# Branch A's result in chunk order: a contiguous VectorE write against a stepped TensorE read

## The edit

`YA` no longer turns its result into the order of positions: it writes two chunk rows next to one another. The branch product of A reads its columns in the order of positions through a view: 8 elements a chunk row apart (128 or 144 bf16 elements, 256 or 288 bytes), then the next chunk. Buffers, waits and instruction counts stay.

```diff
         def ysrc(i, k, ti):
             c0, w = TILES[ti]
             if i == 0:
                 hf = 0 if ti < 2 else 1
-                return ya[hf][:, k, c0 - C0[hf]:c0 - C0[hf] + w]
+                ks = (c0 - C0[hf]) // 8
+                return ya[hf][:, k].rearrange("p (t k) -> p k t", t=8)[:, ks:ks + w // 8, :]
             return (yb if i == 1 else yc)[:, k, c0:c0 + w]
...
                     dve.wait_ge(ACT, at('act_done', 'th', l, hf, q, oc))
-                    vstt(ya[hf][:, oc].rearrange("p (k t) -> p t k", t=8)[:, 2 * q:2 * q + 2, :],
-                         th[:, 0:2 * nch].rearrange("p (t k) -> p t k", t=2), 1.0,
-                         yq[q % 2][:, oc, 0:2 * nch].rearrange("p (t k) -> p t k", t=2), ALU.add, ALU.mult, 'ya', l, hf, q, oc)
+                    vstt(ya[hf][:, oc, 2 * q * nch:2 * (q + 1) * nch], th[:, 0:2 * nch], 1.0, yq[q % 2][:, oc, 0:2 * nch],
+                         ALU.add, ALU.mult, 'ya', l, hf, q, oc)
```

## What the kernel has to compute

```python
z = jax.nn.gelu(y)                                        # y = Re(C h) + D u, over positions
y_a = z * jax.nn.sigmoid(z @ w_glu + b_glu)               # branch A, 512 channels
...
gates = jax.nn.sigmoid(proj[..., o4:].reshape(nb, t, N_BRANCH, D_MODEL) + p['b_gate'])
merged = (gates[:, :, 0] * (y_a @ p['w_br_ssm'])
          + gates[:, :, 1] * (y_b @ p['w_br_gmlp'])
          + gates[:, :, 2] * (y_c @ p['w_br_pool']))
return merged @ p['w_o'], ...
```

## Where the time went without the edit

| what | value |
|---|---|
| median of 3 runs (range) | 3148.68 us (3148.31 to 3166.12) |
| the profiled execution's own time | 3152.55 us |
| its span on the slowest core | 3151.5 us |
| TensorE busy in matmuls | 2197.7 us (70%) |
| VectorE busy | 1955.6 us (62%) |
| ScalarE busy | 1387.6 us (44%) |
| chain that ended last, by engine | VectorE 41%, TensorE 25%, ScalarE 12%, issue 12%, DMA 8% |
| matmuls of the merge, gate products / branch products | x1920, 418.7 us / x800, 195.1 us |

### Its profile

The page is one execution under the profiler, slowest core; times in us unless marked ns, Lnnn a source line. Parts: engine busy times, 40 slices in busy tenths (PEclk is TensorE's granted clock), DMA queues, the critical chain, the costliest instruction groups (busy, mean ns, idle before and its releaser), DMA issues.

```text
span 3151.5 us, 40547 instructions; the slowest of 8 cores (3137.7 to 3151.5 us)
## 1 busy us (share of the span) xinstructions
PE 2197.7 (70%) x11824; PEld 1104.8 (35%) x11824; DVE 1955.6 (62%) x3890; ACT 1387.6 (44%) x2516; POOL 211.4 (7%) x405
## 2 busy tenths in 40 slices
PE   5355475668968787777775554687897778777686
PEld 2222232224533333433442232333453333343343
DVE  5686756645467754777542866545546775577754
ACT  2223233343375545665452232225337564465543
POOL 0110000000001100000001200000000110000000
PEclk9677687879989998989988766898998999898987
DMA  9232342634248321322226313472524731232202
GB/s 178 30 61 49 62 114 43 144 112 104 46 105 142 52 46 61 68 41 38 57 76 178 62 45 67 114 157 61 104 46 105 142 54 44 63 69 41 34 31 80
DMA packets 149303, 246.18 MB, mean 78 GB/s; under 512 B 28896, under 2 KB 94176, under 8 KB 146400
## 3 DMA queue, kind: packets, MB, share of 16 engines
q0 software_dynamic: 61648, 114.06, 23.7%
q1 hardware_dynamic: 87440, 129.55, 12.9%
HBM read 294.89 MB, written 62.71 MB: 113 GB/s over the span
## 4 chain that ended last, share of the span: by engine, by line
DVE 41%; PE 25%; ACT 12%; issue 12%; DMA 8%; DVEq 1%; ACTq 1%; SPq 0%; POOL 0%; POOLq 0%
DVE arena L315 22%; DVE arena L308 14%; ACT arena L324 10%; PE psa L859 7%; PE psa L1729 7%; PE psa L865 3%; PE psa L878 2%; DMA ud<-arena 2%; DVE arena L318 2%; DVE arena L1283 1%; ACT arena L327 1%; DMA arena<-res 1%; DMA arena<-w_br 1%; DMA arena<-yd 1%; PE psa L1723 1%
## 5 line engine op out<-in xcount | busy, mean ns | idle before, releaser
L315 DVE SCALAR_TENSOR_TENSOR arena<-arena 128x512 f32<-128x512 f32 (+11 forms) x1162 | 774.4, 694 | 361.6 <-ACT arena L324 292.3
L324 ACT ACTIVATE arena<-arena 128x384 f32<-128x384 f32 (+7 forms) x1186 | 761.8, 685 | 433.3 <-DVE arena L308 330.0
L1723 PE MATMUL psa<-arena 128*128 128x384 bf16 (+1 forms) x3520 | 738.8, 374 | 249.6 <-ACT arena L327 249.6
L308 DVE TENSOR_TENSOR arena<-arena 128x512 f32<-128x512 f32 (+12 forms) x1274 | 668.2, 542 | 252.8 <-ACT arena L1634 105.9
L1723 PEld LDWEIGHTS psa<-arena 128*128 128x128 bf16 x3520 | 360.6, 104 | 627.5 <-issue 375.9
L315 DVE SCALAR_TENSOR_TENSOR arena<-arena,psa 128x384 f32<-128x384 f32 (+1 forms) x400 | 241.2, 605 | 437.9 <-ACT arena L324 138.3
L327 ACT COPY arena<-psa 128x512 f32<-128x512 f32 (+5 forms) x664 | 271.4, 468 | 528.4 <-DVE arena L318 179.1
L859 PE MATMUL psa<-arena 128*128 128x384 bf16 (+1 forms) x1920 | 418.7, 364 | 56.0 <-ACT arena L324 51.7
L324 ACT ACTIVATE arena<-psa,arena 128x384 f32<-128x384 f32 (+5 forms) x344 | 201.7, 597 | 469.4 <-PE psa L859 245.9
L1729 PE MATMUL psa<-arena 128*128 128x384 bf16 (+1 forms) x1760 | 354.0, 360 | 14.3 <-DVE arena L308 7.8
L859 PEld LDWEIGHTS psa<-arena 128*128 128x128 bf16 x1920 | 192.4, 101 | 244.2 <-issue 98.7
(11 more groups left out here) (69 smaller groups left out, 1082.6 us busy)
## 6 DMA issues: line engine op xcount, KB each, us to landing
arena<-w_up POOLq DMA_DIRECT2D x176, 256.0 KB, 3.8
arena<-w_gate POOLq DMA_DIRECT2D x32, 768.0 KB, 8.0
res<-arena SPq DMA_DIRECT2D x9, 1536.0 KB, 6.6
arena<-res SPq DMA_DIRECT2D x9, 1536.0 KB, 11.1
res<-arena SPq DMA_DIRECT2D x6, 2048.0 KB, 8.2
arena<-res SPq DMA_DIRECT2D x6, 2048.0 KB, 15.2
arena<-w_br POOLq DMA_DIRECT2D x32, 320.0 KB, 9.2
arena<-w_dn POOLq DMA_DIRECT2D x8, 1024.0 KB, 10.8
```

The lines of the kernel that those rows point to most:

```text
L308: return dve.tensor_tensor(out, a, b, op).then_inc(DVE, n('dve_done', *point))
L315: return dve.scalar_tensor_tensor(out, a, s, b, op0, op1).then_inc(DVE, n('dve_done', *point))
L324: return act.activation(out, a, func, **kw).then_inc(ACT, n('act_done', *point))
L1723: x = pe.matmul(ps[:, 0:w], wup[sl_][:, k, :], xb[:, k, c0:c0 + w], start=k == 0, stop=k == KC - 1)
```

## Measured

The kernel now needs 4.2% more time.

The changed kernel takes 4.2% longer: 1.0423 times the kernel before, 95% interval 1.0352 to 1.0495. The runs compared took 3279.6 and 3292.8 us against 3147.7, 3148.3, 3148.7 and 3166.1 us before; from the median of those four, 3148.5 us, that is 131 and 144 us more. In some runs on the chip the cores of one die ran at a lower granted clock whatever the kernel; every ratio here leaves those runs out, so it is not the ratio of the medians over all runs.

The account below looks back on a forecast made before the run. The prediction took VectorE and TensorE each to bound the kernel where touched: 70 us of slower reads less 42 us of gain made +28 us, so 3177 us, range 3100 to 3270 us.

Parts of the forecast that it names:

- 56 us of busy time: Front stages and first half's merges: VectorE's products of 288 and 256 columns, written contiguously, give back about 56 us.
- 42 of them on the path: Part of the second half's products hides behind loads and TensorE, so 42 us of VectorE's gain leave the path.
- The stepped read slows TensorE: In the merges TensorE runs back to back on the chain, so any slowdown of its 320 matmuls is paid almost in full.
- At 1.04 ns a column this is 87 us: Branch A's matmuls in the merges: 192 of 384 columns grow by 0.24 us, 128 of 512 by 0.32, 87 us.
- of which 70 on the path: Of the 87 us added to TensorE, some 70 lengthen the path; the rest falls in the first half's waits.
- +28 us: Whole kernel: 70 us of slower reads on the path less 42 us of VectorE's gain, so 28 us slower.
- The strongest way to the other side: In the merges TensorE reads stepped columns at full rate, only the gain is left, about 3105 us; no chance of its own.

## Afterwards

### Why the prediction was wrong

The kernel became 131 and 144 us slower in its two runs, against a median of 3148.5 us before, because TensorE reads a bf16 column that lies 256 or 288 bytes from the one before it in 1.68 to 1.79 ns, and an adjacent one in 0.42. With only that read changed and the old write kept, the kernel took 1.0528 times its time before, 166 us more; with only the write changed it was 43 us faster (0.9863). The forecast was 3177 us, 28 more than before.

- *VectorE's write with a step of 16 bytes is slow, and made contiguous it gives back 56 us of busy time, 42 of them on the path.* Right: the 64 products gave back 59 us, and the write alone took 43 off the kernel. In the first half's merges it gained less once the read was slow: on the mean of the eight cores 9.9 and 7.2 us in the two layers, against 13.8 and 12.6 with the old read. For the kernel as a whole no smaller gain is shown: put beside the slow read, the contiguous write shortened the spans of the eight cores by 42.6 us on the mean of their profiled executions, and by 44.6 alone.
- *The stepped read slows TensorE, which is back to back on the chain in the merges, and is paid almost in full.* Right. Four matmuls of 384 columns grew from 0.65 to 2.75 us and four of 512 from 0.86 to 3.45, so TensorE has 192 x 0.525 + 128 x 0.65 = 184 us more to do, and the read alone cost the kernel 166, nine tenths of it. About 8 of the 166 were not paid in the read: the product with `w_o` behind the merges, left as it was, took 61.1 us before and 66.0 and 64.6 with the slow read, at a lower granted clock (0.84 and 0.87 against 0.89).
- *At 1.04 ns a column this is 87 us, of which 70 on the path.* This step failed: the stepped read takes 1.68 ns a column in tiles of 512 and 1.79 in tiles of 384. The rate was an estimate taken near ScalarE's copy out of PSUM with a step of 32 bytes (1.25 ns a column), another engine and another memory, where that engine may itself have set the pace. The term of 87 us measures 184, more than twice as much, and the sum is then 166 - 43 = +123 us instead of +28. The 8 and 21 us still missing to the two measured times are within the noise: the read alone took 1.0528 times the time before and the write alone 0.9863, together 1.038, inside the interval of the whole change (1.0352 to 1.0495).
- *The strongest way to the other side was a stepped read at the full rate, 3105 us.* Without the cost of the read the kernel did come out at 3112 to 3116 us. The read at the full rate never happened.

That the cause is the lines of 16 bytes and not the shape of the view was shown by reading the same amount through other views: steps of 16, 64 and 256 bytes took 1.76, 1.67 and 1.68 ns a column, runs of 8 adjacent columns with a jump after each 0.42. Nor is it TensorE's own clock: four stepped matmuls of 512 columns took 3.43 us at a granted clock of 0.50 and 3.45 at 1.00, while contiguous ones took twice as long at 0.50. The Trainium skill says under "SBUF Cachelines" in "Advanced Engine Details and Errata" that SBUF has lines of 16 bytes and that an engine which goes to another line at each access pays for it. The traces agree, with 1.67 to 1.79 ns against 0.42.

### What to carry to other kernels

Turn an order where the data pass once. Here each column of branch A is written once and read by eight output chunks: the step of 16 bytes cost VectorE (1440 - 456)/288 = 3.4 ns a column, one time, while the stepped read cost TensorE about 1.3 ns a column, eight times, on the engine that ends the chain in that stage. Before a matmul is given a stepped moving operand, count how many of its columns share 16 bytes, and take the price from a matmul, not from another engine that reads another memory. Here four columns in 16 bytes were nearly free, two doubled the time and one made it four times as long.

### What the runs showed of the hardware

- TensorE's read of a bf16 moving operand took 0.42 ns a column when adjacent, 0.45 with a step of 4 bytes, 0.89 with 8, and 1.67 to 1.79 with 16 bytes and more, at a granted clock of 1.00 (2.4 GHz). So four columns in 16 bytes are almost as good as eight, and two cost twice as much. The Trainium skill, "Advanced Engine Details and Errata", section "SBUF Cachelines", asks for at least two hits on a line to absorb the latency of the memory. Here two were not enough: two columns in 16 bytes took 0.89 ns each, not 0.42, and the measurement decides.
- The stepped read took the same time at either level of TensorE's clock: four matmuls of 512 columns 256 bytes apart 3.45 us at a granted clock of 1.00 (2.4 GHz) and 3.43 at 0.50 (1.2 GHz). Eight contiguous ones took 1.73 and 3.38.
- Which step from 16 bytes on it is matters little: 64 and 256 bytes took 1.67 and 1.68 ns, 16 and 288 bytes 1.76 and 1.79. Why the latter two are 5 to 7% slower was not tried.
- VectorE's product into bf16 took 5.0 ns a column with a step of 16 bytes in its write and 1.6 without it.
